# Adding the squares of the RMS norm in pairs on DVE before the matmul with ones, with smaller weight and probability rings

## The edit

The squares are written as fp32 to a buffer `SQF` of three slots. After each second one DVE adds two of them and writes the sum as bf16 to where the squares went before. PE waits for the sums and does four matmuls with ones for each norm block. The square of number t waits until the pair that had its slot has been added. The weight ring has 12 slots and `PT` has 3.

```diff
-NSLOT = 14
-NPT = 4
+NSLOT = 12
+NPT = 3
...
+    def square(si, n, tb, ch):
+
+        t = c["sq"]
+        c["sq"] += 1
+        steps.append(("sq", si, n, tb, ch, t))
+        if ch % 2 == 1:
+            steps.append(("sqa", si, n, tb, ch // 2, t))
...
     def squares(si, n, tb):
-        return [emit("sq", si, n, tb, ch) for ch in range(8)]
+        return [lambda ch=ch: square(si, n, tb, ch) for ch in range(8)]
...
                     if quarter == 3:
-                        out.append(emit("sq", si, 3, tb, oc))
+                        out.append(lambda tb=tb, oc=oc: square(si, 3, tb, oc))
...
+        SQF = sb("SQF", [128, 3, 512], F32)
...
-                    for ch in range(8):
-                        pe.wait_ge(sq_done, si, n, tb, ch)
-                        mm = nc.tensor.matmul(ps[:, :], ONES[:, :], src[:, ch, cols(tb)], start=(ch == 0), stop=(ch == 7))
+                    for ch in range(4):
+                        pe.wait_ge(sq_added, si, n, tb, ch)
+                        mm = nc.tensor.matmul(ps[:, :], ONES[:, :], src[:, ch, cols(tb)], start=(ch == 0), stop=(ch == 3))
...
-                    _, si, n, tb, ch = st
+                    _, si, n, tb, ch, t = st
+                    if t >= 3:
+                        act.wait_ge(sq_added, "pair", (t - 3) // 2)
...
-                    dst = Q0 if n == 2 else A
-                    nc.scalar.activation(out=dst[:, ch, cols(tb)], in_=xT[:, ch, cols(tb)],
-                                         func=AF.Square).then_inc(sq_done.h, sq_done.mark(si, n, tb, ch))
+                    nc.scalar.activation(out=SQF[:, t % 3, :], in_=xT[:, ch, cols(tb)],
+                                         func=AF.Square).then_inc(sq_done.h, sq_done.mark(t))
...
+                if kind == "sqa":
+                    _, si, n, tb, k, t = st
+                    dve.wait_ge(sq_done, t)
+                    dst = Q0 if n == 2 else A
+                    nc.vector.tensor_tensor(out=dst[:, k, cols(tb)], in0=SQF[:, (t - 1) % 3, :], in1=SQF[:, t % 3, :],
+                                            op=ALU.add).then_inc(sq_added.h, sq_added.mark("pair", t // 2))
+                    sq_added.note(si, n, tb, k)
```

More of the change, by code:

```diff
@@ L167, in _order @@
     bk = Banks()
-    c = {"load": 0, "use": 0, "rstd": 0, "pt": 0, "den": 0, "bh_free": None, "wd_free": None}
+    c = {"load": 0, "use": 0, "rstd": 0, "pt": 0, "den": 0, "sq": 0, "bh_free": None, "wd_free": None}
     done_with = {}
@@ L279, in out0 @@
                 if oc > 0:
-                    out.append(emit("sq", si, 2, tb, oc - 1))
-            return out + [emit("sq", si, 2, tb, 7)]
+                    out.append(lambda oc=oc: square(si, 2, tb, oc - 1))
+            return out + [lambda: square(si, 2, tb, 7)]
         def fillers():
@@ L383, in ffn @@
                         if oc > 0:
-                            steps.append(("sq", si, n_next, tb, oc - 1))
+                            square(si, n_next, tb, oc - 1)
                         if oc >= 1:
@@ L389, in ffn @@
                     run(rest)
-                    steps.append(("sq", si, n_next, tb, 7))
+                    square(si, n_next, tb, 7)
                     rest = norm_rest(si, n_next, tb)
@@ L603, in _build @@
         sq_done = sem("sq_done")
+        sq_added = sem("sq_added")
         root_done = sem("root_done")
@@ L963, in dve_program @@
                 kind = st[0]
-                if kind == "sc":
+                if kind == "sqa":
[5 more added lines that the diff above has]
+                    sq_added.note(si, n, tb, k)
+                elif kind == "sc":
                     _, si, n, tb, ch, r = st
```

## What the kernel has to compute

```python
def rmsnorm(x, g):
    x32 = x.astype(jnp.float32)
    y = x32 * lax.rsqrt(jnp.mean(x32 * x32, axis=-1, keepdims=True) + RMS_EPS)
    return (y * g.astype(jnp.float32)).astype(x.dtype)

for i in range(DEPTH):
    h = rmsnorm(x, norm_mix[i])
    x = x + (window_gqa_sink(h, ...) if i % 2 == 0 else dilated_mixture_attention(h, ...))
    h = rmsnorm(x, norm_ffn[i])
    x = x + (silu(h @ w_gate[i]) * (h @ w_up[i])) @ w_down[i]
return rmsnorm(x, norm_final)
```

## The kernel as it stood

| what | value |
|---|---|
| time, median of 3 runs (lowest, highest) | 3933.78 us (3933.22, 4036.4) |
| the profiled execution: its own time, its span | 3931.25 us, 3929.7 us |
| PE busy | 3808.8 us, 97% |
| PE weight loads busy | 1956.1 us, 50% |
| DVE busy | 1820.5 us, 46% |
| ACT busy | 1506.4 us, 38% |
| POOL busy | 257.0 us, 7% |
| share of the chain that ended last: PE, ACT, issue, DVE | 90%, 5%, 2%, 2% |
| granted TensorE clock, mean of each core | 0.990 to 0.992 |

### Profiler output for the unedited kernel

The page is one execution under the profiler, slowest core; times in us unless marked ns, Lnnn a source line. Parts: engine busy times, 40 slices in busy tenths (PEclk is TensorE's granted clock), DMA queues, the critical chain, the costliest instruction groups (busy, mean ns, idle before and its releaser), DMA issues.

```text
span 3929.7 us, 68714 instructions; the slowest of 8 cores (3926.8 to 3929.7 us)
## 1 busy us (share of the span) xinstructions
PE 3808.8 (97%) x25760; PEld 1956.1 (50%) x25760; DVE 1820.5 (46%) x3015; ACT 1506.4 (38%) x2709; POOL 257.0 (7%) x480
## 2 busy tenths in 40 slices
PE   6999999999999998999999999999999999899998
PEld 2434444466666663444433344444666666544443
DVE  4673322545655655323466723325465656643224
ACT  5782111344444454110368721013444444530113
POOL 1001000000000000010000010010000000010000
PEclk9999999999999999999999999999999999999999
DMA  5205223122212122232332052131212122132213
GB/s 129 33 1 75 35 33 45 15 31 31 34 26 36 21 36 31 43 52 39 84 112 33 7 75 37 26 52 15 33 26 36 20 39 33 24 54 37 37 20 86
DMA packets 84459, 160.16 MB, mean 41 GB/s; under 512 B 8112, under 2 KB 8112, under 8 KB 84144
## 3 DMA queue, kind: packets, MB, share of 16 engines
q0 software_dynamic: 66816, 121.66, 21.8%
q1 hardware_dynamic: 17328, 34.10, 3.1%
HBM read 260.59 MB, written 16.78 MB: 71 GB/s over the span
## 4 chain that ended last, share of the span: by engine, by line
PE 90%; ACT 5%; issue 2%; DVE 2%; DMA 0%; ACTq 0%; SPq 0%; DVEq 0%
PE ps L770 30%; PE ps L711 20%; PE ps L779 15%; PE ps L789 9%; PE ps L829 3%; PE ps L803 2%; ACT PT L882 2%; PE ps L760 2%; PE ps L702 2%; PE ps L817 2%; PE ps L819 1%; PE ps L735 1%; PE ps L750 1%; DVE A L968 1%; PE ps L723 1%
## 5 line engine op out<-in xcount | busy, mean ns | idle before, releaser
L770 PE MATMUL ps<-A,RING 128*128 128x512 bf16 x5632 | 1227.8, 380 | 4.8 <-DVE SCR L1051 3.2
L711 PE MATMUL ps<-A,RING 128*128 128x512 bf16 x3712 | 883.2, 383 | 15.9 <-DVE A L968 13.0
L770 PEld LDWEIGHTS ps<-A,RING 128*128 128x128 bf16 x5632 | 551.7, 98 | 675.6 <-issue 17.3
L957 DVE TENSOR_TENSOR xT<-ps,xT 128x512 f32<-128x512 f32 x704 | 480.7, 689 | 446.1 <-PE ps L779 305.2
L1016 DVE TENSOR_TENSOR SCR<-ps,PT 128x512 bf16<-128x512 f32 x352 | 243.3, 692 | 906.3 <-PE ps L770 871.9
L882 ACT ACTIVATE PT<-ps 128x512 bf16<-128x512 f32 (+1 forms) x1008 | 520.9, 582 | 350.7 <-PE ps L803 288.2
L900 ACT ACTIVATE PT<-ps 128x512 bf16<-128x512 f32 x352 | 209.8, 597 | 1154.8 <-PE ps L770 1147.4
L779 PE MATMUL ps<-SCR 128*128 128x512 bf16 x2816 | 611.7, 379 | 0.0
L711 PEld LDWEIGHTS ps<-A,RING 128*128 128x128 bf16 x3712 | 343.8, 98 | 448.0 <-issue 69.2
L779 PEld LDWEIGHTS ps<-SCR 128*128 128x128 bf16 x2816 | 275.6, 98 | 332.2
L1086 POOL DMA_DIRECT2D RING<-wts x376 | 199.0, 537 | 2945.9 <-PE ps L711 1052.3
(11 more groups left out here) (68 smaller groups left out, 2192.1 us busy)
## 6 DMA issues: line engine op xcount, KB each, us to landing
RING<-wts POOLq DMA_DIRECT2D x376, 256.0 KB, 5.1
SCR<-wts POOLq DMA_DIRECT2D x88, 256.0 KB, 10.0
xT<-xin SPq DMA_DIRECT2D x16, 1024.0 KB, 9.8
yout<-xT SPq DMA_DIRECT2D x16, 1024.0 KB, 6.4
RD<-sink SPq DMA_DIRECT2D x2, 256.0 KB, 4.5
GAINS<-gains SPq DMA_DIRECT2D x1, 20.0 KB, 1.6
```

What stands on the lines that cost most here:

```text
L711: mm = nc.tensor.matmul(PS[bank[0]][:, :], proj_w(n, kc), A[:, kc, cols(tb)], start=(kc == 0), stop=(kc == 7))
L770: mm = nc.tensor.matmul(ps[:, :], proj_w(n, kc), A[:, kc, cols(tb)], start=(kc == 0), stop=(kc == 7))
L957: nc.vector.tensor_tensor(out=xT[:, oc, cols(tb)], in0=PS[bank[0]][:, :], in1=xT[:, oc, cols(tb)], op=ALU.add).then_inc(added.h, added.mar ...
```

## A guess before measuring

PE was taken to bound the kernel, busy for 97% of the span. The sum was 3934 - 22 (matmuls) + 15 (output projection) + 5 (exposed norms) = 3932 us, 8 times in 10 between 3908 and 3956.

## Measured

The edit cost 1.6% of the run time.

The kernel became slower: 3998.7 us median of four runs against 3985.1 us for the kernel before in the same comparison. The ratio is 1.0164, with a 95% interval of 1.0135 to 1.0194, so about 64 us.

The account below looks back on a forecast made before the run.

Parts of the forecast that it names:

- the price of the adds: 160 adds on DVE, 110 us in all, mostly under PE work; charged 15 us in the output projection, 5 us at exposed norms.
- The gain of the matmuls: Norm blocks: four matmuls fewer give 0.86 us each; 14 waits for squares gain nothing, leaving 26 x 0.86 = 22 us.
- The output projection of layer 1: DVE sets the pace there; eight pairs per sequence, up to 1.3 us more each: up to 21 us, of which 15 taken.
- The other norms: The 14 exposed norms get one add longer: up to 10 us, of which 5 taken; other adds mostly under PE work.
- The price of an add: One add on DVE takes 0.69 us by the nearest fp32 row, 110 us for 160 adds.
- The smaller rings: 12 weight slots hold what every stage uses at once; third probabilities slot comes free before scores are ready: 0 us for both.
- The way to the slower side: In-order wait exposed for most of 160 pairs, also layer 0 attention: 112 us, 4024 us; slower by over 2%: chance 0.04.
- The granted clock: Output projection at the end of layer 1: read at a granted clock of 0.82; the sum has no term for it.

Follow-up runs that it names:

- the stops alone: Kernel with four matmuls and no adds, but DVE waits for the second square of each pair and adds nothing: cores 3926 to 3932 us, ratio 1.0004.
- the adds alone: Kernel with four matmuls and no adds, but DVE does 160 adds on constant data and waits for no square: cores 3929 to 3932 us.
- with both: Kernel with four matmuls and no adds, but DVE waits for second squares and adds constant data; PE awaits no add: cores 3977 to 3981 us, ratio 1.0164.

## Afterwards

### Why the prediction was wrong

The kernel took about 64 us more, where no change was forecast (3932 us, at most 3956), and the main cause is stated first: the 160 adds stand in DVE's in-order queue right behind the square that they need, so that DVE does 110 us of new work and also stands still for 103 us. That makes its own residual adds late and with them the next squares, and PE then waits before its matmuls with ones: 46 us with four matmuls and no adds, 83 us with adds and stops on constant data, 99 us in the full change. With four matmuls and no adds the slowest profiled core (core 2, of which all single numbers here are) took 3905.9 us, against 3929.7 us for the kernel before; with the adds and stops put back on constant data, and no sum waited for by PE, it took 3978.8 us. Those 73 us are more than the 24 us that the four missing matmuls gave back, and they are the main cause. The other 19 us, up to the 3997.5 us of the full change, come with PE waiting for the sums and ACT waiting 11.7 us for slots of the buffer of squares; these two were not separated.

The step that failed is the price of the adds: 5 us outside the output projection and 15 us in it, where weight loads matched between the traces show 48 and 39 us against the kernel with four matmuls and no adds.

**The gain of the matmuls, forecast as 22 us: right in size, with some luck in the count.** The forecast took 0.86 us for each of 26 norm blocks, all 40 but the 14 for which it read 14 waits of PE as one block each. The 14 waits lie in nine blocks. With the adds left out and only four matmuls, the full 0.86 us came back in 23 blocks, 20 us, and small parts of it in a few others; up to PE's last weight load the time fell by 22.1 us, and over the whole span by 23.8 us. In the full change 13 of the 23 blocks keep the gain. The other ten, all beside down projections, have become blocks that PE waits for, and hold it for 1.5 to 3.7 us each. The idle time before the matmuls with ones that a square or an add ended rose from 29.0 us in 14 waits to 96.5 us in 45.

**The output projection of layer 1, forecast as 15 us of at most 21: the mechanism right, the size far too low.** The price for a pair, 1.3 us at most, was nearly right: where residual adds come back to back, the trace shows 1.5 us, from 1.20 us for two of them to 2.72 us with stop and add. But sixteen pairs were counted, and the two stretches grew by 18.0 and 19.9 us, 38 in all. There are 32 pairs, in four token blocks of each sequence, of which the forecast took only eight pairs a sequence. Sixteen pairs at 1.5 us make 24 us and 32 make 49, so that more than sixteen were paid for and not all in full. The forecast also left out that PE idles in the gaps and then runs at a lower granted clock: 0.84 instead of 0.92 on the mean of the stretch. How the 38 us divide between these was not measured.

**The other norms, forecast as 5 us: this is the step that failed most.** The argument was that the adds are "mostly under PE work, since DVE is 46% busy", and that only the 14 norms with an exposed chain would pay for one more link. But 46% is a mean over the kernel, and beside the down projections, where many norms stand, DVE is fuller. One token block of the last down projections took 13.81 us before, with DVE busy for 10.5 of them, eight residual adds and eight scalings. With four matmuls and no adds it took 12.95 us, with the stops alone 13.10, with the adds alone 13.72 and DVE busy for 12.7 of them, with both 15.26, and in the full change 17.31 us. So the adds alone use up nearly all that DVE has left, and stops that almost fit in by themselves then lengthen the block. Over all norms outside the output projections the stops alone cost 4.1 us, the adds alone 10.4 us, and both together 34.1 us. The full change cost 26 us there against the kernel before and 48 us against the kernel with four matmuls and no adds, up to PE's last weight load; 3.5 us more lie behind it. The forecast also had 14 norm blocks pay for a longer chain; PE waited in nine before and in 25 after.

The Trainium skill, Perfetto Trace Analysis, section Optimization Strategy, says that a kernel can have several regimes in which the most contended engine is a different one. This trace agrees: over the whole span of the kernel after PE is busy for 94% and DVE for 48%, but in these 15 us of the output projection DVE is busy for 12.57 us and PE for 10.40 (first and third busy time of the row):

```profile
...
1490.00:1505.00 15.00, 10.40 (x38) 4.19 (x39) 12.57 (x21) 5.09 (x8) 0.00 (x0) 0.77 0.00 0
...
```

**The price of an add, 0.69 us taken from a row with a PSUM input: right.** It measured 688 ns with both inputs and the output in SBUF. The Trainium skill, VectorE: DVE Perf Modes, section on the TRN2 errata, gives 691 ns for an fp32 add of 512 elements, which the trace bears out within 3 ns, for an output in bf16.

**The smaller rings, forecast as 0: right.** With 12 weight slots and 3 slots of probabilities alone the kernel took the time of the kernel before, ratio 0.9982 (0.9951 to 1.0014).

**The way to the slower side was half of the true one.** "The in-order wait is exposed for most of the 160 pairs" was named and priced at 112 us, 4024 us in all. The stops came to 103 us of DVE's idle time in the full change, but idle time of DVE is not time of the kernel: the stops alone cost 24 us, and the adds' own work, which this rival leaves out, cost as much. With both on constant data, stops (112 us) and adds (110 us) make 222 us on DVE, and a third of that, 73 us, became time of the kernel. The sum had most pairs hidden and the rival had most exposed; the measured time lies between the two, above the range.

**The granted clock.** The prediction kept it as it was. Summed from the trace's clock records without the one at the span's very end (10 to 15 us in each), core 2 was at the lower level, 1.2 GHz, for 65 us before and for 143 us after. In the experiments it was 75 us without adds and also 75 us with the adds alone, 92 with the stops alone and 126 with both. The adds alone cost 24 us with no more time at the low level. Half of the clock is lost at the low level, so that by an estimate from these times the 51 us more with both can have cost at most 26 of the 73 us: the clock can be a part of the cause and not the main one. Nor does it explain why both together cost more than the sum outside the output projections: there it was low for 41, 41, 41 and 51 us (none, stop, add, both), at most 5 us of the 20 that are over the sum. What it adds was not isolated.

### What to carry to other kernels

Before work is moved from the engine that bounds a kernel to a "half idle" one, the receiving engine is to be read in the very stretches where the work will stand: its busy time there plus the new work, against the time of the stretch. An instruction that consumes another engine's result costs its own time and also the stop, if it is queued right behind the producer's input; both must fit into the slack together, and here each alone was 24 us and the two were 73. Moving it later in the queue needs buffers for it, or the wait goes over to the producer: with the add moved one chunk later and still three slots, 25 of 68 us came back, DVE's stops fell from 103 to 62 us, and ACT's waits for slots rose from 12 to 104 us.

### What the runs showed that was not expected

- Two loads on one in-order queue added up to more than their sum: 24 us and 24 us alone, 73 us together, over the same 160 places. Where the queue was already full they just summed, 0.98 and 0.61 us alone and 1.58 us together for a pair; where it had slack, the sum was exceeded, 0.15 and 0.77 us alone and 2.31 us together for a token block.
- A norm block with half the matmuls can hold PE for longer: in the last down projections 1.72 us for eight that take squares, 0.86 us for four that take squares, and up to 3.64 us for four that take sums from DVE.
- Stops on DVE went with more time of PE at the lower clock, work on DVE did not: 92 us at 1.2 GHz with the stops alone, 75 us with the adds alone, as without either, though both kernels have the same span (3929.9 and 3929.4 us).
